# Retention scores contracted over all 128 rows, with zeros beside each head's queries

**Profile.** The page is one execution under the profiler, slowest core; times in us unless marked ns, Lnnn a source line. Parts: engine busy times, 40 slices in busy tenths (PEclk is TensorE's granted clock), DMA queues, the critical chain, the costliest instruction groups (busy, mean ns, idle before and its releaser), DMA issues.

```text
span 1887.7 us, 21307 instructions
## 1 busy us (share of the span) xinstructions
PE 1860.7 (99%) x8392; PEld 1539.4 (82%) x8392; DVE 1304.8 (69%) x1355; ACT 859.3 (46%) x979; POOL 0.2 (0%) x4
## 2 busy tenths in 40 slices
PE   6999999999999999999999999999999999999998
PEld 5888888888888888888887888888888888888886
DVE  7998888888887887776655676666655554444464
ACT  6555543333444444645543446444443334444443
POOL 0000000000000000000000000000000000000000
PEclk9999999999999999999999999999999999999999
DMA  9998889998898897685454566777765665556563
GB/s 383 415 415 331 331 337 373 371 357 347 333 349 340 341 350 280 262 319 210 141 183 145 201 239 216 260 280 278 257 210 193 195 190 191 189 190 212 189 194 139
DMA packets 117890, 506.61 MB, mean 268 GB/s; under 512 B 13728, under 2 KB 13984, under 8 KB 98464
## 3 DMA queue, kind: packets, MB, share of 16 engines
q1 hardware_dynamic: 117792, 505.27, 73.4%
HBM read 503.10 MB, written 2.12 MB: 268 GB/s over the span
## 4 chain that ended last, share of the span: by engine, by line
PE 97%; DVE 1%; DMA 1%; ACT 1%; SPq 0%; issue 0%; DVEq 0%; ACTq 0%
PE banks L1117 31%; PE banks L1119 31%; PE banks L1118 31%; PE banks L1150 1%; DMA ada_early<-w_ada_tiles 1%; PE banks L1171 0%; PE banks L1184 0%; PE banks L1224 0%; ACT scratch L750 0%; DVE w_lo L861 0%; PE banks L1195 0%; PE banks L1212 0%; PE banks L1203 0%; DVE scratch L873 0%; ACT scratch L703 0%
## 5 line engine op out<-in xcount | busy, mean ns | idle before, releaser
L861 DVE TENSOR_TENSOR w_lo<-w_raw,w_hi 128x1024 fp32r<-128x1024 f32 x652 | 794.4, 1223 | 490.3 <-ACT w_hi L652 489.5
L652 ACT CAST w_hi<-w_raw 128x1024 fp32r<-128x1024 f32 x652 | 684.9, 1052 | 965.5 <-PE banks L1119 913.0
L1117 PE MATMUL banks<-w_hi,x_split 128*128 128x512 f32 x1776 | 700.1, 394 | 3.2 <-DVE x_split L980 2.5
L1119 PE MATMUL banks<-w_hi,x_split 128*128 128x512 f32 x1776 | 692.8, 390 | 0.0
L1118 PE MATMUL banks<-w_lo,x_split 128*128 128x512 f32 x1776 | 691.9, 390 | 0.0
L1117 PEld LDWEIGHTS banks<-w_hi,x_split 128*128 128x128 f32 x1776 | 333.8, 188 | 72.8 <-issue 3.8
L1119 PEld LDWEIGHTS banks<-w_hi,x_split 128*128 128x128 f32 x1776 | 333.7, 188 | 70.5
L1118 PEld LDWEIGHTS banks<-w_lo,x_split 128*128 128x128 f32 x1776 | 334.0, 188 | 67.3
L1117 PE MATMUL banks<-w_hi,hidden 128*128 128x512 f32 x704 | 274.3, 390 | 0.0
L1119 PE MATMUL banks<-w_hi,hidden 128*128 128x512 f32 x704 | 273.9, 389 | 0.0
L1118 PE MATMUL banks<-w_lo,hidden 128*128 128x512 f32 x704 | 273.9, 389 | 0.0
(11 more groups left out here) (132 smaller groups left out, 631.0 us busy)
## 6 DMA issues: line engine op xcount, KB each, us to landing
w_raw<-w_chunks SPq DMA_DIRECT2D x656, 512.0 KB, 4.2
ada_raw<-w_ada_tiles SPq DMA_DIRECT2D x102, 1024.0 KB, 6.1
ada_early<-w_ada_tiles SPq DMA_DIRECT2D x32, 1024.0 KB, 9.2
ada_raw_low<-w_ada_tiles SPq DMA_DIRECT2D x10, 1024.0 KB, 6.4
gate_row<-gate_rows SPq DMA_DIRECT2D x3, 1024.0 KB, 5.5
residual<-x_t SPq DMA_DIRECT2D x2, 1024.0 KB, 8.0
out_t<-residual SPq DMA_DIRECT2D x4, 512.0 KB, 3.1
table<-tables SPq DMA_DIRECT2D x1, 1664.0 KB, 9.4
```

The lines of the kernel that those rows point to most:

```text
L652: nc.scalar.copy(w_parts(c)[0], raw[:, c % RING, :]).then_inc(hi_ready, 1)
L861: nc.vector.tensor_tensor(lo, raw[:, c % RING, :], hi.bitcast(F32), ALU.subtract).then_inc(lo_ready, 1)
L1117: nc.tensor.matmul(o, x_hi, hi, start=(first and k == k0), stop=False, skip_group_check=True)
L1119: ins = nc.tensor.matmul(o, x_lo, hi, start=False, stop=(last and k == k0 + KC - 1), skip_group_check=True)
```

**Old kernel.**

| what | value |
|---|---|
| time, median of 3 runs (lowest to highest) | 1890.5 us (1889.93 to 1891.09) |
| profiled execution: its time / its span | 1889.64 us / 1887.7 us |
| TensorE (PE) busy | 1860.7 us, 99% of the span |
| weight loads (PEld) busy | 1539.4 us, 82% |
| VectorE (DVE) busy | 1304.8 us, 69% |
| ScalarE (ACT) busy | 859.3 us, 46% |
| chain of waits that ended last | PE 97%, DVE 1%, DMA 1%, ACT 1% |

**Reference program.**

```python
qc = q.reshape(b, n, C, h, dk)          # dk = 64
kc = k.reshape(b, n, C, h, dk)
intra = jnp.einsum('bnihd,bnjhd->bnhij', qc, kc) * decay[None, None]
intra = jnp.einsum('bnhij,bnjhe->bnihe', intra, vc)
...
o = (intra + cross).reshape(b, s, h, dv)
```

**Modification.** The transposed queries of a pair no longer go back into the projections. `keep_qk` copies the two heads' queries into two separate 256-column blocks of a scratch buffer (`alone`), each on its own 64 rows; a new VectorE stage, `clear`, fills the other 64 rows of each block with zeros, for pairs 0 and 1 in `scratch3` and 2 and 3 in `scratch0`. The keys are copied as a whole, as before. `ret_scores` contracts over all 128 rows. In place of one copy of 128 x 512, ScalarE does two of 64 x 256 and one of 128 x 256 for each pair.

```diff
@@ -229,6 +229,7 @@
         put(h0 + 3 * h + 5, ("attend", h), ("split_att", h))
     for i, c in enumerate(ROT_AT):
         put(c, ("rotate", i))
+    put(ROT_AT[1], ("clear", 0), ("clear", 1))
     for j in range(4):
         put(ROT_AT[1] + 2 + j, ("turn_qk", HEADS + j))
     for h in range(HEADS):
@@ -441,6 +442,7 @@
         qk_kept = sem("qk_kept")
         g_silu = sem("g_silu")
         rot_kept = sem("rot_kept")
+        cleared = sem("cleared")
         ra_done = sem("ra_done")
         ra_kept = sem("ra_kept")
         ro_done = sem("ro_done")
@@ -547,6 +549,11 @@
 
             first, second = (AQ + n, AK + n) if n < HEADS else (RQ + n - HEADS, RK + n - HEADS)
             return proj[:, first:second + 1:second - first, :]
+
+        def alone(p):
+
+            buf = (s3, s0)[p // 2].rearrange("p (n h t) -> p n h t", n=2, h=2)
+            return buf[:, p % 2, :, :]
 
         def att_buf(s, h):
             return s[:, (h % 2) * 512:(h % 2) * 512 + 3 * P]
@@ -758,6 +765,14 @@
 
             def keep_qk(n):
                 act.wait_ge(qk_turned, n + 1)
+                if n >= HEADS:
+                    act.wait_ge(cleared, 2)
+                    q = ps[:, 7, 0:T]
+                    for i in range(2):
+                        rows = slice(DK * i, DK * i + DK)
+                        nc.scalar.copy(alone(n - HEADS)[rows, i, :], q[rows, :])
+                    nc.scalar.copy(proj[:, RK + n - HEADS, :], ps[:, 7, T:2 * T]).then_inc(qk_kept, 1)
+                    return
                 nc.scalar.copy(turned_pair(n), ps[:, 7, :].rearrange("p (n t) -> p n t", t=T)).then_inc(qk_kept, 1)
 
             def exp(h):
@@ -1037,6 +1052,18 @@
                 then(nc.vector.tensor_tensor(v[:, :, 1:T:2], x[:, :, 0:T:2], everywhere(sin[:, 1:T:2]), ALU.mult))
                 nc.vector.tensor_tensor(x, u, v, ALU.add).then_inc(rot_kept, 1)
 
+            def clear(buf):
+
+                if buf == 0:
+                    dve.wait_ge(rot_kept, 2)
+                else:
+                    dve.wait_ge(y_ready, HEADS)
+                for p in range(2 * buf, 2 * buf + 2):
+                    for i in range(2):
+                        rows = slice(DK * (1 - i), DK * (1 - i) + DK)
+                        ins = nc.vector.memset(alone(p)[rows, i, :], 0.0)
+                ins.then_inc(cleared, 1)
+
             def decayed(h):
                 dve.wait_ge(ra_done, h + 1)
                 if h >= 2:
@@ -1077,7 +1104,7 @@
             stage = {"ada": ada_tile, "gate_col": set_gate, "mod_scale": mod_scale, "product": product, "hid_lo": hid_low,
                      "residual": residual, "tail_residual": tail_residual, "partial": partial, "inverse": inverse,
                      "final_gain": final_gain, "final": final, "xn": normed, "split_x": split_x, "mask": mask_scores,
-                     "probs": probs, "split_att": att_lo, "rotate": rotated, "ret_scores": decayed, "stats": head_stats,
+                     "probs": probs, "split_att": att_lo, "rotate": rotated, "clear": clear, "ret_scores": decayed, "stats": head_stats,
                      "std": inverse_var, "norm_o": norm_o, "gated": gated, "split_ret": ret_lo}
 
             dve.wait_ge(c_turned, 2)
@@ -1219,8 +1246,7 @@
                     pe.wait_ge(sc_masked, HEADS)
                 else:
                     pe.wait_ge(ra_kept, h)
-                rows = slice(DK * (h % 2), DK * (h % 2) + DK)
-                q, k = proj[rows, RQ + h // 2, :], proj[rows, RK + h // 2, :]
+                q, k = alone(h // 2)[:, h % 2, :], proj[:, RK + h // 2, :]
                 nc.tensor.matmul(ps[:, 4, 0:T], k[:, 0:P], q, start=True, stop=True)
                 nc.tensor.matmul(ps[:, 4, T:T + P], k[:, P:T], q[:, P:T], start=True, stop=True).then_inc(ra_done, 1)
 
```

**Predicted.** The prediction took TensorE to bound the kernel in the mixing stage. Saving 8 x 0.33 = 2.6 us there, with the same columns and the added clears and copies hidden beside TensorE, gave 1887.9 us, range 1886.5 to 1890.0.

**Outcome.** The edit hardly moved the run time (-0.19%).

The changed kernel takes 1886.48 us (median of 16 runs, 1885.7 to 1887.53) against 1890.34 us for the kernel before (16 runs, 1889.09 to 1891.21). The ratio is 0.9981, with a 95% interval of 0.9974 to 0.9988: faster by 0.19%, with bounds on either side of 0.2%. The profiled execution took 1886.38 us, with a span of 1884.6 us. Part of the 3.86 us between the two medians may be the mix of runs: runs with a mean granted clock of 0.993 took about 1 us longer than those with at least 0.998, and of the latter the medians are 1889.63 us for the kernel before (12 runs, from the experiments' set) and 1886.37 us for the changed one (5 runs), 3.3 us apart.

What follows compares the result with a forecast made beforehand.

Steps and rivals of the forecast that it cites:

- TensorE bounds the kernel here: Mixing stage: TensorE busy throughout the stretches shown, VectorE and ScalarE about half, so TensorE's time between score matmuls sets the end.
- the loss comes from going from 128 rows to 64 and back: Retention scores on TensorE: 0.33 us a head put down to the row change, gone with zeros in the other head's rows.
- 0.33 us a head, 2.6 us in all: Retention scores: scores stretch 3.79 us against output stretch 3.46 us, both adding 768 columns; eight heads save 2.6 us.
- the neighbouring chunk with the retention output: Yardstick in the mixing stage: twelve chunk matmuls plus one head's output, six passes of 128 columns, 3.46 us.
- the idle time ahead of the half-row weight loads: Scores' weight loads on TensorE: idle 2.8 us in eight places, 0.35 us a head, against 0.6 us for the output's.
- clears and longer copies are hidden: Beside TensorE: eight VectorE clears end by 965.1 us, before ScalarE's first copy; three copies take 1.1 us, leaving about 0.9 free.
- the feared way to a slower kernel: Half-row penalty stays, and late clears or longer copies hold each of four turnings about 1 us: 1894.5 us; slower, chance 0.03.
- the mis-sized term: Retention scores on TensorE: the saving of 8 x 0.33 = 2.6 us from no longer changing row counts.
- The likeliest class: Whole kernel: time within 0.2% of the kernel before, chance 0.84; faster by over 0.2% had 0.13, slower 0.03.

**Why the prediction was right, and where it was too small.**

The main cause: TensorE lost about 0.2 us at each of the two changes a head between 64 and 128 rows, 0.41 us a head, and full rows took all sixteen away. The retention stage, from the first turning of a rotated pair to the end of the last head's output, went from 67.99 to 64.67 us. With only the contraction put back to 64 rows, and all the new copies and clears kept, the kernel took 1889.71 us beside 1889.68 us of the kernel before.

- That TensorE bounds the kernel here, so that what it saves reaches the end: right. The stage lost 3.32 us and the span 3.1 us, with 0.25 us of difference already there ahead of the stage.
- That the loss comes from going from 128 rows to 64 and back: right, and the experiments tell it from a price of each half-row pass. Giving the half-row scores twice cost 5.26 us, the full-row ones 5.36 us, so further half-row passes are no dearer; with four changes a head in place of two, at the same number of half-row passes, the kernel took 1893.18 us, another 3.5 us.
- That this is 0.33 us a head, 2.6 us in all: too small, and this is the step that failed, in its size. It measured 0.41 us a head, 3.3 us in all. The forecast took the neighbouring chunk with the retention output, 3.46 us, for what the chunk with scores, 3.79 us, would become. That chunk became 3.42 us, 0.04 us less, and the output's own fell to 3.42 us as well, though nothing in it was edited, another 0.04 us. With the contraction alone put back to 64 rows the output's chunk took 3.47 us again; but with each head's scores given twice it took 3.43 us behind half rows and 3.44 us behind full rows, so that the return to full rows does not by itself explain the 0.04 us. Why it fell stays open.
- That the idle time ahead of the half-row weight loads, 0.35 us a head, agrees with the 0.33 us: in part luck. Idle time of that size is recorded on entry to half rows alone, also where the row count changed four times a head, and with full rows it fell by 2.2 us in all (2.8 to 0.6), not by 3.3 us.
- That clears and longer copies are hidden: right. The clears ended at 965.81 us, 0.7 us later than estimated, because VectorE needed 2.83 us for all eight and the rotation ended 0.26 us later in this execution; the first copy started at 966.07 us after ScalarE's own chunk work. Three copies took 1.13 us (1.1 was said), and 0.88 us were free before the next turning (0.9 was said). No turning was held, so the feared way to a slower kernel did not come about.
- The forecast of 1887.9 us was 1.4 us too high, and the measured median lies 0.02 us under the low end of the range, 1886.5 us. Of that, 0.7 us is the mis-sized term. The rest of the 3.86 us between the two medians, beyond the stage's 3.3 us, was not traced to a line; the kernel before by itself had medians of 1890.34 and 1889.68 us in two sets of runs, which is as much, and against the second the gain is 3.2 us.
- The likeliest class, within 0.2%, holds by the ratio of 0.9981, but only just: the interval reaches to 0.9974. With 0.41 us a head the sum would have given 3.3 us, 0.17%: the same class, so the class does not tell the two sizes apart.

The Trainium skill, TensorEngine Tiling (Array Packing), section Key Properties, says that changing the tiling mode, as opposed to the tile, drains TensorE. The trace fits it: about 0.2 us for each change between 64 and 128 rows, and on entry to half rows the weight load starts only with its own matmul, where with full rows the scores' first load starts 0.22 us ahead. The Trainium skill, TensorE: Matmul & The Clock Gate, section Why this matters for your kernels, says in its row on small-K matmuls that a single matmul over 32 rows takes the same time as one over 128. For 64 rows the trace agrees in the middle of a half-row run (0.43 us against 0.44 us from start to start), and adds that the two edges of such a run together cost 0.38 to 0.41 us here.

**What to carry to other kernels.**

A short matmul over 64 rows amid full-row work cost TensorE two changes of the row count, about 0.2 us each here, whether a head's scores were given once or twice. Where TensorE is the bound, fill the rows with zeros on an engine that has time. Gathering half-row matmuls, so that one pair of changes serves many, may pay too: giving the half-row scores twice cost no more than giving full-row ones twice (5.26 against 5.36 us). Gathering the heads was not tried. Where TensorE isn't the bound, the loss may cost nothing. When a neighbouring stretch serves as the yardstick for a loss, remember that it can move as well: here it fell by 0.04 us, an eighth of the 0.33 us that were read off it. The sum of both stretches, from start to start, gives the whole.

**What the runs showed of the hardware that was not expected.**

The change back to full rows costs about as much as the change to half rows: with the half-row scores given twice, entry cost 0.20 us and exit 0.18 us against full rows. And the records split one loss over three places: the first weight load idle by 0.35 us, the first pass of the first matmul longer (0.48 us before, where full rows take 0.38 us), and the chunk's next matmul late. No one of them gives the whole; start to start over two chunks does (7.25 against 6.84 us).
